# Two 256-column products made one of 512 columns in the query blocks and the wide layer's second half

### Which function is being tuned?

```python
def peer_ffn(h, wq, keys, u, v):          # twice; h is the normed x
    q = (h @ wq).reshape(B, S, PEER_HEADS, 2, half)      # 1024 -> 2048
    s1 = jnp.einsum('bshd,hnd->bshn', q[..., 0, :], keys[:, 0])
    s2 = jnp.einsum('bshd,hnd->bshn', q[..., 1, :], keys[:, 1])
    ...                                   # top 16 of each, top 16 of sums
    act = jax.nn.gelu(jnp.einsum('td,ted->te', ht, u[et]))
    return jnp.einsum('te,ted->td', gt * act, v[et])
...
u2 = rms_norm_2(h, norm2_g[layer]) * (1 + scale2) + shift2
ff = jnp.square(jax.nn.relu(u2 @ mlp_w1[layer])) @ mlp_w2[layer]   # 1024 -> 4096 -> 1024
h = h + gate2 * ff
```

### Which lines change?

High and low activations lie side by side, and one product of the high weight part covers both, 512 columns, into the whole bank: the left half gets the high activations' share, the right half the low ones'. The low weight part still adds 256 columns to the left half. The halves are added on the way out: for a query block ScalarE copies the right half and VectorE adds the left one to it; in the wide layer VectorE adds each half, gated, to x. The first query block, the last chunk of the wide layer and every fourth block of its chunks (whose low activations lie elsewhere) stay as they were. The normed activations are made after other query blocks than before, and the store of x is issued after the first four expert tiles instead of ahead of them.

```diff
@@ -315,7 +315,9 @@
     hlo = nc.alloc_sbuf_tensor_at("r_hlo", [128, 2048], F32R, offset=hT_at)
     hhi_raw_r = hhi[:, :].bitcast(F32)
     hhi_raw_f = arena[:, AR:AR + 2048]
-    GH, GL = in_f32r("gh", 0, 2048), in_f32r("gl", 2048, 2048)
+    G = in_f32r("g", 0, 4096)
+    GH, GL = G[:, 0:2048], G[:, 2048:4096]
+    g_pairs = G[:, :].rearrange("p (w x) -> p w x", w=2)
     SH, SL = ([in_f32r(f"s{w}{i}", AR + 2048 * (i + 1) + 1024 * (w == "l"), 1024) for i in range(2)] for w in "hl")
     hhiv, hlov = chunks(hhi[:, :], 8), chunks(hlo[:, :], 8)
     ghiv, glov = chunks(GH[:, :], 8), chunks(GL[:, :], 8)
@@ -420,6 +422,18 @@
         pe.wait_ge("lo", n)
         for k in range(a):
             last = pe.matmul(out, l[:, k, :], s[0][:, k0 + k, :], False, stop and k == a - 1)
+        last.then_inc("wdone", n)
+
+    def mm_pairs(pe, n, b, pair, first, start=True, stop=True):
+
+        h, l = sh(n), sl(n)
+        both = PS[:, b, :].rearrange("p (w t) -> p w t", w=2)
+        pe.wait_ge("hi", n)
+        for k in range(8):
+            pe.matmul(both, h[:, k, :], pair[:, :, 256 * k:256 * k + 256], start and k == 0, False)
+        pe.wait_ge("lo", n)
+        for k in range(8):
+            last = pe.matmul(PS[:, b, 0:256], l[:, k, :], first[:, k, :], False, stop and k == 7)
         last.then_inc("wdone", n)
 
     def block_T(pe, n, b, evicted, after_norm=None):
@@ -1284,11 +1298,12 @@
                 sp.wait_ge("wdone", EV_OUT[0])
             sp.dma_start(keysb, io[f"keys{layer}"].rearrange("(p f) -> p f", p=128)).then_inc("keys", layer)
 
-            sp.wait_ge("sq", k, 7)
-            sp.wait_ge("h", k, 6)
-            sp.wait_ge("hP", k, 7)
-            sp.dma_start(io["xs"], xTf[:, :]).then_inc("x_out", layer)
             for i, (src, freed, _) in enumerate(tiles):
+                if i == 4:
+                    sp.wait_ge("sq", k, 7)
+                    sp.wait_ge("h", k, 6)
+                    sp.wait_ge("hP", k, 7)
+                    sp.dma_start(io["xs"], xTf[:, :]).then_inc("x_out", layer)
                 if i == 140:
                     sp.wait_ge("prod", layer, 63)
                     sp.wait_ge("x_out", layer)
@@ -1298,7 +1313,7 @@
 
         gain = lambda c: P(f"f{layer}", c)
 
-        OWN = (0, 1, 2, 4, 5, 6)
+        NORMED = {2: 0, 3: 3, 4: 1, 5: 7, 6: 2, 8: 4, 10: 5, 12: 6}
 
         def peer_po(po):
             norm_po(po, k, gain)
@@ -1322,13 +1337,14 @@
                 ac.wait_ge("wdone", n)
                 if p >= 2:
                     ac.wait_ge("scored", layer, p - 2, 1)
-                ac.activation(qTb[p % 2][:, j, :], PS[:, (i + 1) % 4, 0:256], COPY).then_inc("q", layer, p, j)
+                if i:
+                    ac.activation(qTb[p % 2][:, j, :], PS[:, (i + 1) % 4, 256:512], COPY).then_inc("q_half", layer, p, j)
                 if i == 0:
                     scale_ac(ac, k)
                 elif i == 2:
                     turned_scale(ac, k, 7)
-                if 1 <= i < 9:
-                    c = (*OWN, 3, 7)[i - 1]
+                if i in NORMED:
+                    c = NORMED[i]
                     ac.wait_ge("hP" if c % 4 == 3 else "h", k, c)
                     ac.activation(hhiv[:, c, :], hT[:, c, :], COPY).then_inc("hhi", k, c)
                 if j == 3 and p >= 1:
@@ -1503,14 +1519,22 @@
         def peer_ve(ve):
             for i, n in enumerate(n for p in WQ for n in p):
                 lo(ve, n + 1)
-                if 1 <= i < 7:
-                    c = OWN[i - 1]
+                if i in NORMED and NORMED[i] % 4 != 3:
+                    c = NORMED[i]
                     ve.wait_ge("rr", k)
                     ve.scalar_tensor_tensor(hT[:, c, :], xT[:, c, :], gain(c), rr_, MUL, MUL).then_inc("h", k, c)
-                if 2 <= i < 8:
-                    c = OWN[i - 2]
+                if i - 1 in NORMED and NORMED[i - 1] % 4 != 3:
+                    c = NORMED[i - 1]
                     ve.wait_ge("hhi", k, c)
                     ve.tensor_tensor(hlov[:, c, :], hT[:, c, :], hhiv[:, c, :].bitcast(F32), SUB).then_inc("hlo", k, c)
+                p, j = i // 4, i % 4
+                q, of = qTb[p % 2][:, j, :], PS[:, (i + 1) % 4, 0:256]
+                if i:
+                    ve.wait_ge("q_half", layer, p, j)
+                    ve.tensor_tensor(q, of, q, ADD).then_inc("q", layer, p, j)
+                else:
+                    ve.wait_ge("wdone", n)
+                    ve.tensor_copy(q, of).then_inc("q", layer, p, j)
             pick, spent = choices(ve), 0
 
             def hots(g):
@@ -1626,7 +1650,7 @@
                     gained_block(pe, n, 1, (ghiv, glov), k, ("q", layer, 0, 0), (7,) if layer else (6, 7))
                 else:
                     bank_wait(pe, (i + 1) % 4)
-                    mm_T(pe, n, PS[:, (i + 1) % 4, 0:256], (ghiv, glov))
+                    mm_pairs(pe, n, (i + 1) % 4, g_pairs, ghiv)
                     emptied[(i + 1) % 4] = ("q", layer, i // 4, i % 4)
                 if i == 1:
                     turn_scale(pe, k, 7)
@@ -2194,8 +2218,10 @@
         g5 = ga.rearrange("p t (h b) -> p t h b", b=3)
         items = [(c, hk, br) for c in range(4) for br in range(2) for hk in range(2)]
 
-        hidr, hidl = ([in_f32r(f"h{w}{u}", at + 2048 * u, 2048) for u in range(3)] + [last_]
-                      for w, at, last_ in (("h", 1024, hhi), ("l", 7168, hlo)))
+        hid3 = in_f32r("hid3", 1024, 12288)
+        hid_pairs = hid3[:, :].rearrange("p (w x) -> p w x", w=2)
+        hidr, hidl = ([hid3[:, at + 2048 * u:at + 2048 * u + 2048] for u in range(3)] + [last_]
+                      for at, last_ in ((0, hhi), (6144, hlo)))
         hidden = [(arena[:, 7168:13312] if i < 24 else hTf)[:, 256 * (i % 24):256 * (i % 24) + 256] for i in range(32)]
 
         wideh, widel = (chunks(in_f32r(f"wide{w}", at, 2112)[:, :], 8) for w, at in (("h", 14912), ("l", 17024)))
@@ -2616,12 +2642,19 @@
                 ve.tensor_tensor(hidden[i], rb[i % 4], rb[i % 4], MUL).then_inc("hid2", i)
             hidden_low(31)
             ends = [ns[3] for ns in W2]
+
+            def wide_residual(c):
+                gate = mod[:, 40 + c:41 + c]
+                ve.wait_ge("wdone", ends[c])
+                ve.wait_ge(*ve.scalar_tensor_tensor(xT[:, c, :], PS[:, c, 256:512], gate, xT[:, c, :], MUL, ADD).then_inc("dveC"))
+                ve.scalar_tensor_tensor(xT[:, c, :], PS[:, c, 0:256], gate, xT[:, c, :], MUL, ADD).then_inc("x", 5, c)
+
             for c, ns in enumerate(W2):
                 for n in ns:
                     if n != W2[0][0]:
                         lo(ve, n)
                 if c:
-                    residual_add(ve, 5, ends, c - 1, lambda c: mod[:, 40 + c:41 + c])
+                    wide_residual(c - 1)
             residual_add(ve, 5, ends, 7, lambda c: mod[:, 40 + c:41 + c])
 
 
@@ -2861,7 +2894,10 @@
                 for u, n in enumerate(ns):
                     pe.wait_ge("hidhi", 8 * u + 7)
                     pe.wait_ge("hidlo", 8 * u + 7)
-                    mm_T(pe, n, PS[:, c, 0:256], (chunks(hidr[u][:, :], 8), chunks(hidl[u][:, :], 8)), u == 0, u == 3)
+                    if u < 3 and c < 7:
+                        mm_pairs(pe, n, c, hid_pairs[:, :, 2048 * u:2048 * u + 2048], chunks(hidr[u][:, :], 8), u == 0, False)
+                    else:
+                        mm_T(pe, n, PS[:, c, 0:256], (chunks(hidr[u][:, :], 8), chunks(hidl[u][:, :], 8)), u == 0, u == 3)
                 emptied[c] = ("x", 5, c)
 
         return last_sp, last_po, last_ac, last_ve, last_pe
```

### What did one profiled run look like?

How to read it: one execution, slowest core, us unless ns; L and a number is a source line. 1 busy time by engine, 2 the same in 40 slices (tenths; PEclk the granted TensorE clock), 3 DMA queues, 4 the chain that set the end, 5 groups by cost and what they waited for, 6 DMA issues and landing times.

```text
span 2396.9 us, 41643 instructions
## 1 busy us (share of the span) xinstructions
PE 2367.5 (99%) x16544; PEld 2189.4 (91%) x16544; DVE 1711.6 (71%) x3247; ACT 1330.3 (56%) x2520; POOL 442.0 (18%) x386
## 2 busy tenths in 40 slices
PE   8999999999999999999999999999999999999999
PEld 8899999999888888877999999998888878899999
DVE  7966999778777777666599977775555554747864
ACT  6665445766544444566544466665555554666643
POOL 4700000788200000010000038870000000001000
PEclk9999999999999999999999999999999999999999
DMA  7233555443577777732255554346555565234452
GB/s 282 80 135 114 184 185 178 149 132 126 193 264 265 259 255 264 273 141 97 98 187 184 184 168 132 127 130 210 193 193 193 193 218 219 111 114 168 176 192 72
DMA packets 93200, 421.82 MB, mean 176 GB/s; under 512 B 10296, under 2 KB 12880, under 8 KB 85072
## 3 DMA queue, kind: packets, MB, share of 16 engines
q1 hardware_dynamic: 92720, 418.82, 50.9%
q10 hardware_dynamic: 288, 0.34, 0.1%
HBM read 415.96 MB, written 3.16 MB: 175 GB/s over the span
## 4 chain that ended last, share of the span: by engine, by line
PE 93%; DVE 4%; ACT 2%; issue 1%; DMA 0%; ACTq 0%; DVEq 0%
PE PS L170 92%; ACT mem L181 1%; DVE mem L191 1%; DVE r_sl L191 1%; ACT r_sh L181 1%; PE PS L173 0%; DVE mem L199 0%; DVE mem L205 0%; ACT L188 0%; DMA mem<-in_v 0%; DMA cst<-in_cst 0%; DVE mem L211 0%; DVE mem L202 0%; ACT r_hhi L181 0%; DVE mem L195 0%
## 5 line engine op out<-in xcount | busy, mean ns | idle before, releaser
L191 DVE TENSOR_TENSOR r_sl<-mem,r_sh 128x1024 fp32r<-128x1024 f32 (+2 forms) x750 | 895.1, 1194 | 517.9 <-ACT r_sh L181 516.4
L181 ACT ACTIVATE r_sh<-mem 128x1024 fp32r<-128x1024 f32 (+2 forms) x750 | 768.7, 1025 | 521.6 <-PE PS L170 467.5
L170 PE MATMUL PS<-r_hhi,r_sh 128*128 128x256 f32 (+1 forms) x2832 | 718.9, 291 | 7.7 <-ACT r_sh L181 3.2
L170 PE MATMUL PS<-r_hlo,r_sh 128*128 128x256 f32 (+1 forms) x2704 | 668.1, 285 | 1.0 <-DVE r_hlo L199 0.9
L170 PEld LDWEIGHTS PS<-r_hhi,r_sh 128*128 128x128 f32 (+1 forms) x2832 | 542.9, 192 | 17.1 <-issue 9.6
L170 PEld LDWEIGHTS PS<-r_hlo,r_sh 128*128 128x128 f32 (+1 forms) x2704 | 518.6, 192 | 5.7 <-DVE r_hlo L199 3.1
L196 POOL TENSOR_SCALAR xT<-cst,mem 128x128 f32<-128x128 f32 x256 | 332.3, 1310 | 550.9 <-ACT mem L181 497.9
L170 PE MATMUL PS<-r_hhi,r_sl 128*128 128x256 f32 (+1 forms) x2832 | 401.2, 283 | 0.6 <-DVE r_sl L191 0.6
L181 ACT ACTIVATE mem<-PS 128x256 f32<-128x256 f32 (+26 forms) x558 | 185.1, 341 | 331.1 <-PE PS L170 330.7
L170 PEld LDWEIGHTS PS<-r_hhi,r_sl 128*128 128x128 f32 (+1 forms) x2832 | 366.6, 192 | 1.5 <-DVE r_sl L191 1.0
L170 PE MATMUL PS<-r_sh,r_ch 128*128 128x512 f32 x1024 | 276.5, 391 | 1.3 <-ACT r_sh L181 1.3
(11 more groups left out here) (169 smaller groups left out, 2616.1 us busy)
## 6 DMA issues: line engine op xcount, KB each, us to landing
mem<-in_u SPq DMA_DIRECT2D x256, 512.0 KB, 3.8
mem<-in_v SPq DMA_DIRECT2D x256, 512.0 KB, 4.4
mem<-in_w SPq DMA_DIRECT2D x16, 2048.0 KB, 7.9
mem<-in_ada SPq DMA_DIRECT2D x48, 512.0 KB, 4.2
mem<-in_in SPq DMA_DIRECT2D x9, 2048.0 KB, 7.9
mem<-in_wq SPq DMA_DIRECT2D x8, 2048.0 KB, 8.1
mem<-in_od_in SPq DMA_DIRECT2D x6, 2048.0 KB, 10.2
mem<-in_ev_in SPq DMA_DIRECT2D x5, 2048.0 KB, 13.6
```

Of the source, the lines that this page charges most:

```text
L170: return self.did(self.e and self.e.matmul(out, lhsT, rhs, start=start, stop=stop, skip_group_check=skip))
L181: return self.did(self.e and self.e.activation(out, in_, func, **kw))
L191: return self.did(self.e and self.e.tensor_tensor(out, a, b, op))
```

### What were the times without the change?

| what | value |
|---|---|
| median of 3 runs | 2398.96 us |
| profiled execution | 2398.77 us, span 2396.9 us |
| granted TensorE clock in the span | 0.996 of full speed |
| TensorE busy | 2367.5 us (99%) |
| VectorE busy | 1711.6 us (71%) |
| ScalarE busy | 1330.3 us (56%) |
| ScalarE, high part of a weight | 768.7 us in 750, mean 1025 ns |
| VectorE, low part of a weight | 895.1 us in 750, mean 1194 ns |
| ScalarE, copies out of a bank (256 columns and other forms) | 185.1 us in 558, mean 341 ns |

### Faster or slower?

Change in run time: +0.27%.

The changed kernel takes 2404.51 us (median of 11 runs, 2400.69 to 2406.38) beside 2397.97 us for the kernel before in the same runs: ratio 1.0027, 95% interval 1.0018 to 1.0036. One run of the kernel before took 4028.74 us and is left out of the ratio. The change makes the kernel 6.5 us slower (4.3 to 8.6 by the interval), where a gain of about 5 us was forecast.

The account below looks back on a forecast made before the run. TensorE was taken to set the end. 408 pairs in 51 blocks save 5.4 us, and the added copies and adds stay off its path, giving 2393.8 us, range 2391.8 to 2396.8.

Parts of the forecast that it names:

- The price of a product: Query stages and wide layer: a 512-column product costs 13.3 ns less than two of 256; 408 pairs save 5.4 us.
- The step that failed: End of each query stage: last scores await copy and add in series, covered by the third group's scores; no cost.
- The rival: Query blocks: copy, then add before next split stalls TensorE about 0.35 us in each of 30; some 2404 us; chance 0.04.
- The second residual add of each chunk of the wide layer: Wide layer: the added second residual add hides behind the next chunk, and the last chunk keeps its old form; no cost.
- A gain ahead of the expert blocks passes on to the end: After each changed stage: its earlier end carries through, because the next stage follows on TensorE; no size of its own.

### Why was the prediction wrong?

The main cause: in each of the two expert layers TensorE stands idle for 3.3 us (3.32 and 3.31) before the last group of scores, because VectorE does the last query block's add behind the split of the first expert weight. With nothing but these two instructions of VectorE exchanged, the changed kernel took 2393.1 us beside 2397.19 before, a ratio of 0.9981 (0.9972 to 0.9990), where the change as it was made has 1.0027 (1.0018 to 1.0036).

- **The price of a product.** Forecast: two products of 256 columns take 240 ns and one of 512 takes 226.7, 13.3 ns less, 5.4 us in 408 pairs. Right in kind, but the term is too large, by a quarter in the total: the eight pairs of a block take 1.84 us, 230 ns each, so a pair saves 10 ns and not 13.3, and a block takes 2.79 us for 2.88. The three stages gain 1.25, 1.26 and 1.83 us once the add stands ahead of the split, 4.3 us in all. The price had been read from products of 512 columns that lie side by side; these read theirs from two places. Whether that is the reason was not tried.

- **The step that failed:** "the last scores wait for the copy and the add in series, but the third group's scores run on TensorE meanwhile". The two durations were right: 0.38 us for the copy, 0.42 us for the add, against 1.8 us of scores. What was left out is what stands ahead of the add in VectorE's queue. In every block VectorE splits the next weight and then adds. Behind the last block the next weight is the first expert weight; ScalarE makes its high part only after it has copied the third group's scores, and those copies wait for the very products that were to hide the add. So the chain is scores, two copies, high part, low part, add: it ends at 203.45 us, although the half that the add needs was ready at 198.82 us and VectorE had been idle for 5.40 us. The Trainium skill, page Perfetto Trace Analysis, section Tensor Engine Instruction (MATMUL, LD_WEIGHTS), calls the queues of ScalarE, VectorE and GpSimd strictly first in, first out; the trace agrees, the add was ready 4.2 us before it ran.

- **It could have been read before the change.** In the kernel before, the trace has this split at 202.96 us, 3.65 us behind the start of the scores (199.31 us, where the last query block's products have been issued), with VectorE idle for 6.62 us ahead of it:

```profile
199.31 3.73 PE L170 MATMUL PS<-mem 128*128 128x128 f32 x32
...
202.96 1.22 DVE L191 TENSOR_TENSOR r_sl<-mem,r_sh 128x1024 fp32r<-128x1024 f32 x1 [6.62 <-ACT r_sh L181]
```

Idle time in front of an instruction shows when a queue will let through what is put behind it, and not that it is free.

- **The clock.** The forecast had no term for it. A wait of about 3 us costs more than itself when TensorE's clock falls from 2.4 to 1.2 GHz behind it: in the kernel before with such a wait alone (3.0 us a layer, no other change) each layer lost 5.8 us in the profiled execution, and the kernel took 2406.97 us, a ratio of 1.0039 (1.0025 to 1.0053). In the changed kernel's trace the clock fell in layer 1 and not in layer 0, which cost about 1.6 us. With products of constants in the place of both waits, so that TensorE loses the same time a layer and isn't idle, the ratio was 1.0007 (0.9998 to 1.0016) instead of 1.0027, and the trace has the full clock there. The difference is 4.8 us, with an uncertainty of about 3 us. Not all of it need come from behind the two waits. The mean granted clock of the timed runs is 0.9956 in the changed kernel and 0.9975 with the waits filled, but 0.9967 in the kernel before (in the runs beside the experiments); and in a stage that the change leaves as it was, from 2040 to 2060 us, the profiled executions of the kernel before and of the changed kernel have 0.91, and that with the waits filled has 1.00. Beside the kernel before, the changed one lacks 0.0011 of the clock, an estimate of 2.6 us in 2400. The sum: 4.3 us gained, 2 x 3.3 us waited, 2.6 to 4.8 us of clock, 4.9 to 7.1 us slower; 6.5 us measured (4.3 to 8.6). How often the clock falls behind each of the two waits stays open. The Trainium skill, page TensorE: Matmul & The Clock Gate, section What's actually happening, says that the low clock is the default and that activity releases it; the trace agrees in so far as the low clock at these waits came behind idle time of 3.0 and 3.31 us and ended while TensorE worked.

- **The rival.** The prediction's slower case, some 2404 us by a stall of about 0.35 us in each of 30 query blocks, met the time by chance and not by its cause: in the 28 other blocks VectorE releases no wait of TensorE, and the copy and add in series cost nothing once the last add is ahead of the split.

- **What was right.** The second residual add of each chunk of the wide layer is hidden, as forecast: with the wide layer's part of the change alone the last stretch of TensorE is 203.83 us instead of 205.67. A gain ahead of the expert blocks passes on to the end, as forecast, and so does a loss: the expert blocks gave nothing back.

### What carries over to other kernels?

When an operation moves to another engine, read what stands ahead of it in that engine's queue, above all at the last turn of a loop, where the work fetched ahead already belongs to the next stage. Put the operation that releases the bottleneck engine ahead of work that isn't needed yet; here that order alone turned 1.0027 into 0.9981. And where the bottleneck is TensorE, a single wait of 3 us has to be priced with the clock that may fall behind it: here that added 1.6 to 2.8 us where it fell, and nothing behind one wait.

### What did the runs show of the hardware?

- The clock's fall behind such a wait isn't fixed by the wait's length. In one execution of the changed kernel it fell behind 3.31 us of idle time and not behind 3.32 us; in the run with the wait alone it fell behind 3.0 us in both layers, and each fall cost 2.8 us there. Why the two layers differ wasn't tried.
- A 512-column product whose moving operand lies in two pieces of 256 columns took 230 ns; one in a single piece takes 226.7 ns. Whether the two pieces make the difference was not isolated.
- A product of 128 columns of two float32 constants leaves two records, about 116 ns apart (30 from 200.02 to 203.50), as the products of the scores do: 15 products filled what 30 were meant to.
